# One layer of a streaming encoder on one core: gate products by block sums, and five output pieces in place of four

### Which function is being tuned?

```
h = h + sum over e of combine[:, e] * (silu(t @ w1[e]) * (t @ w3[e])) @ w2[e]
pe = rmsnorm(p @ w_ple, g_ple)
gate = sigmoid(rmsnorm(h, g_pg) @ w_pg + b_pg)
out = h + gate * pe
```

### Which lines change?

The gate product of pieces 0 to 2 is computed by seven products of blocks in place of eight. A piece's turned columns are split into 2 x 2 blocks (two halves of tokens, two halves of the 512 inner columns) and the w_pg rows into 2 x 2 blocks (inner halves, and 1024 output columns each). DVE forms sums and differences of the blocks: four of the turned columns (`turn_sum`, 128x256) and eight of the w_pg rows (`sum_1` to `sum_4`, 128x1024; three of the four kinds are written over w_pg rows that have been used). TensorE makes fourteen half products of two matmuls, and DVE adds each into one or two blocks of z (`add_half`, sixteen additions in place of eight). TensorE waits for the sums (`gate_sums`) before products 2, 3 and 6. There is one buffer for turned columns in place of two.

The last 512 columns of open experts and gate become two pieces of 256. A w2 load of these pieces still fills one place, but as two DMAs of two k each way, with rows of 256 columns. Piece 3's gate product (two matmuls a unit) runs in the stage of piece 4, and the closing units have two matmuls each. Two of the last four w_pg loads come ahead of the w2 loads of piece 4. On DVE the `out_based` of a unit is issued ahead of the `out_done` of the one before. The load of the bias waits until piece 2's gate products no longer need the area it shares with `gate_sum`.

```
-PIECES = 4
+WIDTHS = (512, 512, 512, 256, 256)
+PIECES = len(WIDTHS)
...
+SEVENS = 3
+HALVES = 14
+MADE = 12
...
-        hT_pieces = part(8192, 2 * 4 * T, 2, 4, T)
+        hT_piece = part(8192, 4 * T, 4, T)
+        turn_sums = part(8192 + 4 * T, 4 * 2 * P, 4, 2, P)
+        gate_sum = part(2048, 2048, 2, 1024)
...
+                    dst = places[place].rearrange("p (e k n) -> p k e n", e=QUAD, k=2)
+                    for half in range(2):
+                        sp_q.dma_start(dst[:, half, :, :], w2_v[e:e + QUAD, :, 2 * k + half, at:at + 256].rearrange("e p n -> p e n")
+                                       ).then_inc(open_loaded[place], 16)
...
             pool.wait_ge(open_used, OPEN_CHUNKS - 4)
+            pool.wait_ge(gate_ps, signals_before(SEVENS) - 2)
             pool.dma_start(bpg, b_pg.partition_broadcast(P).rearrange("p a d -> p (a d)")).then_inc(ple_loaded, 16)
...
+                if i == 3:
+                    continue
+                column = min(i, 3)
...
                 dve.wait_ge(turn_ps, 2 * i + 2)
+                if i:
+                    dve.wait_ge(gate_sums, MADE * min(i, SEVENS))
...
+            def add_half(i, s, blocks, op=ALU.add, first=False):
+                n = s % 2
+                if s < HALVES - 2:
+                    dve.wait_ge(gate_ps, signals_before(i) + s + 1)
...
+                    dve.wait_ge(open_used, w_pg_used(i, 2 * n + 1))
+                for t, half in blocks:
+                    piece = z_block(t, half, n)
+                    if first and i == 0:
+                        ins = dve.tensor_copy(piece, ps[:, n, :])
+                    else:
...
+                        ins = dve.tensor_tensor(piece, piece, ps[:, n, :], op)
+                ins.then_inc(gate_added, 1)
...
+            def turn_sum(i, w, a, b, op):
+                if w in (1, 3):
+                    dve.wait_ge(gate_sums, MADE * i + (w + 1) // 2)
+                dve.tensor_tensor(turn_sums[:, w, :, :], a, b, op).then_inc(gate_sums, 1)
...
+            def sum_1(i, u):
+                dve.tensor_tensor(gate_sum[:, u, :], rows_of(i, u, 1), rows_of(i, u, 0), ALU.subtract).then_inc(gate_sums, 1)
+            def sum_2(i, u):
+                dve.wait_ge(gate_sums, MADE * i + 4 + u)
+                dve.tensor_tensor(rows_of(i, u, 0), rows_of(i, 2 + u, 1), gate_sum[:, u, :], ALU.subtract).then_inc(gate_sums, 1)
+            def sum_3(i, u):
...
+            def sum_4(i, u):
...
+            def seven_products(i):
...
+                turn_sum(i, 0, turned(1, 0), turned(1, 1), ALU.add)
+                turn_sum(i, 1, turn_sums[:, 0, :, :], turned(0, 0), ALU.subtract)
+                turn_sum(i, 2, turned(0, 0), turned(1, 0), ALU.subtract)
+                add_half(i, 0, [(0, 0)], first=True)
+                sum_1(i, 0)
+                add_half(i, 1, [(0, 0)], first=True)
+                sum_1(i, 1)
+                add_half(i, 2, [(0, 0)])
+                turn_sum(i, 3, turned(0, 1), turn_sums[:, 1, :, :], ALU.subtract)
+                add_half(i, 3, [(0, 0)])
+                sum_2(i, 0)
+                sum_2(i, 1)
+                sum_3(i, 0)
+                sum_3(i, 1)
+                add_half(i, 4, [(0, 1)], first=True)
+                add_half(i, 5, [(0, 1)], first=True)
+                add_half(i, 6, [(1, 0), (1, 1)], first=True)
+                add_half(i, 7, [(1, 0), (1, 1)], first=True)
+                sum_4(i, 0)
+                sum_4(i, 1)
...
+            out_based(0)
             for u in range(len(OUT_UNITS)):
-                out_based(u)
+                if u + 1 < len(OUT_UNITS):
+                    out_based(u + 1)
                 out_done(u)
...
+                    for part_k in range(rows_k):
+                        k_ = rows_k * k + part_k
+                        for e in range(QUAD):
+                            at = 512 * e + width * part_k
+                            ins = mm(ps[SLOTS * e:SLOTS * e + SLOTS, 4 + m % 2, 0:width], HDNs[:, QUAD * q + e, k_, :],
+                                     rows[:, at:at + width], start=(k_ == 0), stop=(k_ == 3))
...
+            def half_product(i, s, y, w, begins=True, ends=True):
...
+                v_ = halves_before(i) + s
+                if v_ >= 2:
+                    pe_.wait_ge(gate_added, v_ - 1)
+                for u in range(2):
+                    ins = mm(ps[:, n, :], y[:, u, :], w(u)[:, 512 * n:512 * n + 512], start=(begins and u == 0), stop=(u == 1),
+                             skip_group_check=not begins)
...
+            def products(i, which):
...
+                        half_product(i, n, turned_block(0, 1), rows(1, 0))
...
+                        half_product(i, 2 + n, turned_block(0, 0), rows(0, 0))
...
+                        pe_.wait_ge(gate_sums, MADE * i + 8)
+                        half_product(i, 4 + n, turn_sums[:, 1, :, :], rows(0, 0), begins=False)
...
+                        pe_.wait_ge(gate_sums, MADE * i + 10)
+                        half_product(i, 6 + n, turn_sums[:, 2, :, :], rows(0, 1), begins=False)
...
+                        half_product(i, 8 + n, turn_sums[:, 0, :, :], lambda u: gate_sum[:, u, :])
...
+                        half_product(i, 10 + n, turn_sums[:, 3, :, :], rows(1, 1), begins=False)
...
+                        pe_.wait_ge(gate_sums, MADE * i + 12)
+                        half_product(i, 12 + n, turned_block(1, 1), rows(1, 0))
...
-                for kk in range(4):
+                for kk in range(piece_k(PIECES - 1)):
                     rows = in_place("w_pg", PIECES - 1, kk, 0)
...
-                    gate_unit(i - 1, 2 * q)
-                    if q < OPEN_QUADS - 1:
-                        gate_unit(i - 1, 2 * q + 1)
+                    if i <= SEVENS:
+                        if q < OPEN_QUADS - 1:
+                            products(i - 1, 2 * q)
+                            products(i - 1, 2 * q + 1)
+                    else:
+                        gate_unit(i - 1, 2 * q)
+                        if q < OPEN_QUADS - 1:
+                            gate_unit(i - 1, 2 * q + 1)
```

More of the change, by code:

```diff
@@ L161, in open_pair_used, with piece_at, piece_k, w2_loads @@
     return QUAD_CHUNKS * q + in_quad
+def piece_at(i):
+    return sum(WIDTHS[:i])
+def piece_k(i):
+    return WIDTHS[i] // P
+def w2_loads(i):
+    return WIDTHS[i] // 128
+def stage_base(i):
+    return OPEN_CHUNKS + sum(OPEN_QUADS * w2_loads(s) + piece_k(s - 1) for s in range(1, i))
 def w2_used(i, q, k):
@@ L167, in w2_used, with halves_before, signals_before, load_signals @@
         return QUAD_CHUNKS * q + 4 * W13_CHUNKS + k + 1
-    return OPEN_CHUNKS + 20 * (i - 1) + 4 * q + k + 1
+    return stage_base(i) + w2_loads(i) * q + k + 1
 def w_pg_used(i, kk):
-    return OPEN_CHUNKS + 20 * i + 16 + kk + 1
+    return stage_base(i + 1) + OPEN_QUADS * w2_loads(i + 1) + kk + 1
+SEVENS = 3
+HALVES = 14
+MADE = 12
+def halves_before(i):
+    return HALVES * min(i, SEVENS) + 8 * max(i - SEVENS, 0)
+def signals_before(i):
+    return (HALVES - 2) * min(i, SEVENS) + 7 * max(i - SEVENS, 0)
+def load_signals(load):
+    return 512 // WIDTHS[load[1]] if load[0] == "w2" else 1
+def turned_halves(i):
+    return sum(piece_k(s) // 2 for s in range(i))
 def out_units():
@@ L188, in piece_loads @@
     for i in range(1, PIECES):
-        w2_ = [("w2", i, q, k) for q in range(OPEN_QUADS) for k in range(4)]
-        w_pg_ = [("w_pg", i - 1, kk, 0) for kk in range(4)]
+        w2_ = [("w2", i, q, k) for q in range(OPEN_QUADS) for k in range(w2_loads(i))]
+        w_pg_ = [("w_pg", i - 1, kk, 0) for kk in range(piece_k(i - 1))]
         order += w_pg_ + w2_
-    return order + [("w_pg", PIECES - 1, kk, 0) for kk in range(4)]
+    return order + [("w_pg", PIECES - 1, kk, 0) for kk in range(piece_k(PIECES - 1))]
 def place_pieces():
@@ L212, in place_pieces @@
         after, uses = free[place]
+        uses += load_signals(load) - 1
         placed[load] = (place, after, uses + 1)
-        free[place] = (w2_used(i, q, k) if what == "w2" else w_pg_used(i, q), uses + 1)
+        last = what == "w_pg" and i == PIECES - 1
+        free[place] = (math.inf if last else w2_used(i, q, k) if what == "w2" else w_pg_used(i, q), uses + 1)
     return placed
@@ new lines, in turned, with rows_of @@
+            def turned(t, half):
+                return hT_piece[:, 2 * half:2 * half + 2, P * t:P * t + P]
+            def turn_sum(i, w, a, b, op):
+                if w in (1, 3):
+                    dve.wait_ge(gate_sums, MADE * i + (w + 1) // 2)
+                dve.tensor_tensor(turn_sums[:, w, :, :], a, b, op).then_inc(gate_sums, 1)
+            def rows_of(i, kk, half):
+                place, _, uses = PLACED["w_pg", i, kk, 0]
+                dve.wait_ge(open_loaded[place], 16 * uses)
+                return places[place][:, 1024 * half:1024 * half + 1024]
@@ L1708, in _ @@
                 add_piece(i)
-                if i:
+                if i and i <= SEVENS:
+                    for n in range(2):
```

(13 more changed lines are left out.)

133 lines of the change are left out of this document (88 added, 45 removed).

### Where does the old version spend its time?

How to read it: one execution, slowest core, us unless ns; L and a number is a source line. 1 busy time by engine, 2 the same in 40 slices (tenths; PEclk the granted TensorE clock), 3 DMA queues, 4 the chain that set the end, 5 groups by cost and what they waited for, 6 DMA issues and landing times.

```text
span 1336.4 us, 13864 instructions
## 1 busy us (share of the span) xinstructions
PE 1053.5 (79%) x5940; PEld 486.1 (36%) x5940; DVE 390.5 (29%) x528; ACT 173.3 (13%) x336; POOL 33.9 (3%) x42
## 2 busy tenths in 40 slices
PE   8999999999957786766766766577576666899998
PEld 4458886446422332222222222223232212233333
DVE  1778858955412122211221220000000000111116
ACT  2211417113200110000000000000000000110112
POOL 0111000000000020000000000000000000000000
PEclk9999999999978998888888887877787878899999
DMA  9553336486999999999999999999999999999991
GB/s 352 158 195 119 142 127 252 149 305 265 424 427 432 430 427 427 429 428 428 429 432 433 425 424 428 414 430 424 418 427 416 426 430 408 384 394 389 395 351 63
DMA packets 89468, 476.13 MB, mean 356 GB/s; under 512 B 10096, under 2 KB 10496, under 8 KB 67904
## 3 DMA queue, kind: packets, MB, share of 16 engines
q1 hardware_dynamic: 83312, 471.88, 86.6%
q0 software_dynamic: 560, 2.88, 0.6%
q10 hardware_dynamic: 5536, 0.47, 0.4%
HBM read 473.12 MB, written 2.10 MB: 356 GB/s over the span
## 4 chain that ended last, share of the span: by engine, by line
DMA 49%; PE 47%; SPq 1%; issue 1%; DVE 0%; ACT 0%; DVEq 0%
DMA ring<-in_w 49%; PE ps L2008 7%; PE ps L1820 7%; PE ps L2221 6%; PE ps L2300 5%; PE ps L2395 4%; PE ps L1793 4%; PE ps L2355 3%; PE ps L1772 2%; PE ps L2413 2%; PE ps L2187 2%; PE ps L2368 1%; SPq L606 1%; SPq L525 1%; PE ps L2002 1%
## 5 line engine op out<-in xcount | busy, mean ns | idle before, releaser
L2300 PE MATMUL ps<-ring,area 128*32 128x512 f32 x1024 | 162.6, 788 | 124.2 <-DMA ring<-in_w 124.2
L2221 PE MATMUL ps<-ring,area 128*32 128x512 f32 x976 | 148.5, 728 | 116.8 <-DMA ring<-in_w 116.8
L1548 DVE TENSOR_TENSOR h<-ps,h 128x2048 f32<-128x2048 f32 x32 | 73.3, 2291 | 288.9 <-PE ps L2187 288.8
L2300 PEld LDWEIGHTS ps<-ring,area 128*32 128x32 f32 x1024 | 42.7, 137 | 231.2 <-issue 231.2
L2221 PEld LDWEIGHTS ps<-ring,area 128*32 128x32 f32 x976 | 31.7, 122 | 213.9 <-issue 213.5
L1603 DVE TENSOR_TENSOR hT<-area,ps 128x128 f32<-128x128 f32 x16 | 4.6, 288 | 317.2 <-ACT area L1003 317.2
L2355 PE MATMUL ps<-ring,hT 128*32 128x512 f32 x472 | 58.3, 627 | 7.7 <-DMA ring<-in_w 4.8
L2264 PE MATMUL ps<-ring,area 128*32 128x512 f32 x496 | 56.5, 595 | 4.8 <-DMA ring<-in_w 4.8
L1820 PE MATMUL ps<-ring 128*128 128x256 f32 x256 | 56.9, 380 | 0.0
L2180 PE MATMUL ps<-area,hs 128*128 128x128 f32 x448 | 56.4, 279 | 0.0
L2180 PEld LDWEIGHTS ps<-area,hs 128*128 128x128 f32 x448 | 52.2, 192 | 8.0 <-issue 8.0
(11 more groups left out here) (336 smaller groups left out, 1105.0 us busy)
## 6 DMA issues: line engine op xcount, KB each, us to landing
ring<-in_w SPq DMA_DIRECT2D x126, 2048.0 KB, 20.7
ring<-in_w SPq DMA_DIRECT2D x63, 1024.0 KB, 15.4
ring<-in_w SPq DMA_DIRECT2D x14, 4096.0 KB, 25.2
ring<-in_w_in SPq DMA_DIRECT2D x28, 1024.0 KB, 11.0
ring<-in_w_out SPq DMA_DIRECT2D x16, 1024.0 KB, 9.6
ring<-in_w_pg SPq DMA_DIRECT2D x11, 1024.0 KB, 14.2
area<-in_w SPq DMA_DIRECT2D x2, 2048.0 KB, 15.0
hs<-in_w SPq DMA_DIRECT2D x4, 1024.0 KB, 14.5
```

Source lines behind the costliest of these rows:

```text
L1548: dve.tensor_tensor(h[:, t, :], ps[:, bank:bank + 4, :].rearrange("p b n -> p (b n)"), h[:, t, :], ALU.add).then_inc(acc_done, 1)
L2221: ins = mm(ps[SLOTS * g:SLOTS * g + SLOTS, 0, :], XG[:, b, k, SLOTS * e:SLOTS * e + SLOTS], s[:, D_EXP * kk:D_EXP * kk + D_EXP], start=(k ...
L2300: ins = mm(ps[SLOTS * g:SLOTS * g + SLOTS, 0, :], XG[:, b, k, SLOTS * e:SLOTS * e + SLOTS], s[:, D_EXP * kk:D_EXP * kk + D_EXP], start=(k ...
```

### What were the times without the change?

| | |
|---|---|
| Median of 3 runs | 1338.64 us (1338.3 to 1338.9) |
| The profiled execution | 1338.43 us, of which 1336.4 us are the span of the trace |
| TensorE busy | 1053.5 us (79%) |
| VectorE busy | 390.5 us (29%) |
| ScalarE busy | 173.3 us (13%) |
| Mean granted clock of TensorE | 0.904 of 2.4 GHz |
| Read from HBM | 473.12 MB, 356 GB/s over the span |
| Shares of the chain that ended last | DMA 49%, PE 47% |

### What did the forecast say?

It took bytes to bound pieces 1 and 2, and TensorE the changed stages of pieces 3 and 4. 10.8 - 7.4 + 2.0 = 5.4 us gave 1344.0 for the median; forecast range 1341 to 1346, 8 in 10 from 1336.0 to 1348.5.

### Faster or slower?

The edit hardly moved the run time (+0.31%).

The changed kernel takes 1342.9 us (median of 7 runs, 1341.1 to 1344.2) where the kernel before takes 1338.6 (7 runs, 1338.1 to 1338.9). The ratio is 1.0031, with a 95% interval of 1.0021 to 1.0041, so it is slower, by 0.3%. The profiled execution is the fastest of the seven: 1341.08 us, of which 1339.3 are span, 2.9 more than the span of before. The forecast was 1344.0, and the sign and about the size came out. The way there did not: a gain of 3.0 us stood in no term of the sum, a cost was 2.0 us too small and a gain 1.5 us too small. Together they put the span 2.5 us under its forecast, and only the median, 1.8 us above the profiled execution, brings the time within 1.1 us.

A forecast was written before the change was run, and what follows sets the result against it.

The forecast's parts named there:

- The bytes set pieces 1 and 2: Pieces 1 and 2 wait for transfers, so the next stage still starts at 1249.40 despite fewer matmuls.
- The first rival: In pieces 1 and 2 loads move up with TensorE, 6.9 us come through, time 1337.1; chance 0.20.
- the rest: Bias load, SyncE's 16 extra DMAs and the last square: no cost; the bias's 2.5 us of bytes only change place.
- its own last paragraph: Signs: piece 3's stage starts within 1 us of 1249.4; an early start or gate end before 1307 refutes it.
- the gain put at nothing for the gate products of pieces 0 and 1: Matmuls saved in the stages of pieces 1 and 2 are covered by transfers: 0, or 6.9 us without cover.
- The stages of pieces 3 and 4: TensorE bounds them, 37.6 and 24.5 us; the last gate unit ends at 1311.5, not 1300.70: +10.8 us.
- The 3.0 us for 1 MiB: Narrow w2 loads of pieces 3 and 4, in 1 KB rows: 3.0 us for 1 MiB, bounds 2.71 and 5.42.
- The closing: Nine closing units, half of the matmuls, VectorE at 2.15 us a unit: -7.4 us with the shorter turn.
- The sum: 10.8 - 7.4 + 2.0 = 5.4 us more, so 1343.8 for the profiled kind of execution and 1344.0 for the median.
- The +2.0: In the closing, TensorE idles 4.0 us before unit 2, the clock falls to half and delays units: 2.0 us.
- that rival: The clock falls at the end of piece 2 too, a 7.3 us low stretch loses 3.6: 1347.6; chance 0.10.
- The prediction's estimate that 16 more DMAs would add 32 us: Cutting w2 loads in two, at about 2.0 us fixed cost per DMA; the prediction set this aside for queued loads.

The follow-up runs named there:

- sevens_alone: Changed kernel with the last 512 columns kept as one piece (seven products and overlapped closing stay): 1339.29 us, ratio 1.0007.
- bias_twice: Changed kernel with the bias also loaded, for nothing, at its old place ahead of the w2 loads: 1345.37 us, ratio 1.0055.
- bias_late: Kernel before, with only the bias load moved behind the last w2 load: 1335.94 us, ratio 0.9981.
- halves_alone: Changed kernel with eight gate units of four matmuls for pieces 0 to 2 in place of the seven products: 1344.30 us, ratio 1.0044.
- thin_units: Changed kernel with one matmul in place of two in gate units 0 to 6 of piece 3: 1337.86 us, ratio 0.9995.
- nine_banks: Changed kernel with a PSUM bank of its own for each closing unit but the ninth: 1342.31 us, ratio 1.0027.
- closing_in_turn: Changed kernel with VectorE's old order, each closing unit finished before the next one's product is added: 1348.63 us, ratio 1.0080.
- short_tail: Changed kernel with 512 columns kept, bias load behind the last w2 load, product 6 and quad 2's scatter before the last w2 product: 1335.26 us, ratio 0.9979.

### Why the prediction came out, step by step

**The bytes set pieces 1 and 2: right.** sevens_alone shows it best: with 10.3 us less of matmuls its last chunk lands at 1293.1, beside 1292.5 before, and the time stays. The first rival, that the loads follow TensorE, fell with bias_twice.

**The step that failed is "the rest": the bias load.** The prediction says that its 2.5 us of bytes "are the same in another place", and costs the move at nothing. Where bytes set the pace, a load moved from ahead of the last w2 chunk to behind it isn't in the same place. It is worth 2.6 us by bias_late and 2.5 by bias_twice. The stage of piece 3, which the prediction wanted within 1 us of 1249.4, started at 1246.37. By its own last paragraph an early start there makes the prediction wrong, and in this step it is, though the time lies inside its range. To it belongs the gain put at nothing for the gate products of pieces 0 and 1: its cover went partly away with the bias load, and 1.2 us of the 6.9 came through in the traces (1246.37 beside 1247.53 in halves_alone).

**The stages of pieces 3 and 4: 64.1 us, predicted 62.1.** TensorE is the bound there. The 3.0 us for 1 MiB came out (349 GB/s), and the last bytes, 1302.2 in thin_units, lie near the 1301.9. The 2.0 us are many small shares: w2 products took 1.86 us and not 1.8, two scatters 1.92 and one alone 1.06 and not 0.9 each, and four half products (sixteen MATMUL instructions) 7.12 and not 6.87 where they follow a wait. Dividing a row's time by its count leaves out what each change from one kind of work to the next cost in these rows. The wait for VectorE's sums was 1.19 us, predicted 1.3.

**The closing: 28.8 us, predicted 30.3.** TensorE stood still for 4.08 us (4.0) and the clock fell as forecast. But it was low for 3.4 us and cost 0.85 + 0.35 = 1.2 us in place of 2.0. The prediction read a low stretch of 7.3 us from the earlier trace rows; by the figures there (0.85 in the half microsecond to 1151.5, 0.83 in that to 1158.5) it is 6.8. In halves_alone the clock was low for 6.8 us at this place, and its closing took 29.6 us. Beside the 27.4 of nine_banks, where the clock held, the fall cost 1.4 us in the changed kernel's execution and 2.2 in that one, so the 2.0 lies within what occurs. The cadence was 2.05 us in place of 2.15.

**The sum.** In the span: -3.0 where nothing stood, +12.8 for +10.8, and -6.9 for -7.4 + 2.0 = -5.4, together +2.9 for +5.4. The +2.0 made up for part of the -3.0, and the median lies 1.8 us above the profiled execution. That the time came within 1.1 us of the forecast is to that extent luck. The spread of the changed kernel's runs (3.2 us; 1.0 in bias_late) fits a fall of the clock at the end of piece 2 in some of them. It is shown in two of the three other profiled executions of the same code up to there, closing_in_turn and nine_banks, where the stage of piece 3 starts 2.3 and 3.1 us later; in thin_units the clock held there. For the changed kernel itself only one execution was profiled, without that fall, so it stays likely and not shown. The prediction gave that rival 0.10, because no gap as short as 1.7 us had been followed by a fall in its rows; the row at 1180.37 above shows one, right behind a gap of 1.59. In the same execution gaps of 1.14 and 1.64 us at the end of piece 2 were not followed by one.

### What carries over to other kernels?

Where the transfers of a stretch set its pace, every load in it counts by whether it stands ahead of the last one that is needed, small loads on other queues too; look for those first, because moving one is a line (bias_late takes 2.6 us off the kernel before, short_tail with all its edits 3.2). Work saved on an engine that waits for bytes is not gone but stored: it pays when the bytes come earlier or when the order of the work is changed (nothing beside bias_late, 1.4 us in the changed kernel, 7.1 in the order of short_tail for the same matmuls). Until then it turns into waits, and behind these the clock fell in some executions (5.47 us for scatters of 3.63). When a duration is halved for half the columns, add what each short run costs by itself: over some two dozen runs of matmuls it came to about 2 us.

### What did the runs show of the hardware?

Loads of 512 KB in rows of 1 KB land much sooner after their issue. The landing times of three such loads in the changed kernel, beside the 14.3 us of 1 MiB in rows of 2 KB:

```profile
L665 SPq DMA_DIRECT2D ring<-in_w x3: 1317/1401/1817, 1287.8 to 1291.0; - x3
...
DMA to landing us min/median/max: 7.3/7.5/9.1
```

At 349 GB/s, 7.5 us are 2.6 MB of backlog; at 387 GB/s, 14.3 us are 5.5 MB. In packets (one a row) that is 2,560 and 2,700, an estimate from these rows, so the queue seems to hold a number of packets and not of bytes. No run tests this by itself, and over all 28 such loads, among which w_pg loads with longer rows stand, the median is 8.8 us.

The rate of a load falls with its rows: 428 GB/s at 16 KB (worked out in the prediction) and 387 at 2 KB, 349 at 1 KB. The Trainium skill (DMA: Bandwidth & Descriptors, Why small descriptors are slow) has a fixed cost of about three cycles for each packet, beside one cycle for each 32 bytes. By that, an estimate from the page, 2 KB rows need 67 cycles and two of 1 KB 70, so 1 MiB would go from 2.71 to 2.83 us. The runs show 3.0, some two and a half times that increase.

The prediction's estimate that 16 more DMAs would add 32 us rests on a fit that the Trainium skill (DMA: Bandwidth & Descriptors, Anatomy of one DMA) gives for DMAs issued on GpSimd's path, and SyncE issues these loads. So the 2.71 us for 1 MiB don't speak against that section; they show no more than that SyncE's queued loads here don't pay such a cost one after another.
